# A two-layer hybrid decoder on one core: order of the recurrence's first two chunks, and constant products behind three norms

## The chip, the cores and the metric

The kernel runs on one core of one Trainium2 chip. The metric is the device time of one execution in microseconds (us), the lower the better.

## The reference, cut to what matters

```python
h = concatenate([meta_tokens, x])                      # 16 + 256 tokens, 1024 features, float32
h = layer_norm(ALPHA*h + sliding_window_attention(h))  # norm 0
h = layer_norm(ALPHA*h + swiglu(h))                    # norm 1 (dense feed-forward, 2816 hidden)
h = layer_norm(ALPHA*h + rwkv7_time_mix(h))            # norm 2
h = layer_norm(ALPHA*h + moe_swiglu(h))                # norm 3 (8 experts, 2 per token, 3584 hidden)
# in rwkv7_time_mix, 16 heads of 64, token by token:
sa = einsum('bhij,bhj->bhi', S, a_t)
S = S*w_t + sa[..., None]*b_t + v_t[..., None]*k_t
y = einsum('bhij,bhj->bhi', S, r_t)
```

## The kernel before

**Tiling.** Activations lie with the features on the 128 partitions (8 tiles of 128 features) and the 272 tokens along the free side. Weights stream from HBM as 394 slabs of 1 MB into a ring of seven; ScalarE rounds each slab (`w_hi`), VectorE keeps what is left (`w_lo`), and TensorE multiplies hi by hi, lo by hi and hi by lo (`products`, lines 565 to 589). Products of plain float32 operands go through TensorE in two passes, each with a weight load of its own, so that the profile counts two for one `pe.matmul`. Each engine runs a program of its own in a fixed order and waits on semaphores.

**The start.** TensorE makes the position biases (L627, three products of 33 rows), VectorE copies them, and then TensorE waits for `s_line` and for rounded inputs and multiplies the first slab (keys), the value slab and the first query slab.

**A norm** (`layer_norm`, on TensorE at line 606). TensorE sums the features over the partitions with `ones_d` (L611, L616), VectorE subtracts the mean (L1547), ScalarE squares (L1221), TensorE sums the squares (L620). Then VectorE (L1549), ScalarE (square root, L1223) and VectorE (reciprocal L1551, scaling L1553) follow one another, and ScalarE adds the bias (L1231, for norm 0 also L1227 for the rounded value, whose rest VectorE computes at L1564). TensorE has nothing to do from its last sum until the first normed tile is there. Behind norm 0 stands the dense feed-forward. Behind norm 1 stand VectorE's mixtures (L1651; one per tile for the gate, then two per tile for decay and `a`) and TensorE's low-rank products of them (L782, L788, then L815, L806, L809). Behind norm 2 stands the router (L1034), and then the transposes of the tokens (L1026).

**The recurrence** is computed in five chunks: chunk 0 has the 16 meta tokens, chunks 1 to 4 have 64 tokens each. In each chunk:
- `first`: products of `a` and `k` with `r` and `kk` (`with_r_kk`, L908), transposes of values, `b` and `k` (`transposed`, L917), one product per head (L889); VectorE masks them, GpSimd prepares `ttm`, ScalarE keeps `bk`.
- `level`: one step of doubling in the inverse of a triangular matrix, 3 levels in chunk 0 and 5 in the others. TensorE makes `u`, ScalarE copies it (`um`), TensorE makes `tu` and `tut`, VectorE adds them (`t+`). Everything goes by two halves of the heads (g = 0, 1). `u` stands in banks 0 and 1, `tu` and `tut` in banks 2 and 3, for every chunk alike. GpSimd masks one operand (`otm`) in one of two buffers, two levels ahead at most.
- `x`, `sa`, `y`, `s`: with the state `st` that the chunk before left.

`recurrence_order` (line 81) writes one list of these parts, which all engines follow. Before, it is: first 0, the three levels of chunk 0, then first 1, x 0, level 1.0, sa 0, level 1.1, s 0, levels 1.2, 1.3, 1.4, and from there for each chunk c its state parts in turn with first and levels of chunk c+1. A level's `u` waits for `t+` of the level before it; `first` of a chunk waits for the last `t+` of the chunk before. `dv` (line 925) is TensorE's wait for a named step of VectorE, ScalarE or GpSimd.

Of the kernel before, what the change touches and what calls it, by code (L numbers as in the profile page):

```python
# [25 lines left out]
P = 128  # L26
# [38 lines left out]
N_CH = 1 + SEQ // CH  # L65
# [15 lines left out]
def recurrence_order():  # L81

    def halves(names, c, i=0):
        return [(x, c, i, g) for x in names for g in range(2)]

    parts = {}  # L90
    for c in range(N_CH):
        more = ["bk"] if c < N_CH - 1 else []
        parts["first", c] = (halves(["b_ra", "k_ra", "l_v"] + more, c),
                             halves(["b_ra", "k_ra", "ttm0", "ttm", "tm0", "tm", "vnat"] + more, c))
        for i in range(len(levels_of(c))):
            both = ("tu", "tut") if i < len(levels_of(c)) - 1 else ("tut",)
            parts["level", c, i] = (halves(["u"], c, i) + [(x, c, i, g) for g in range(2) for x in both],
                                    halves(["otm", "um", "t+"], c, i))
        parts["x", c] = halves(["x"], c), halves(["xm"], c)
        parts["sa", c] = halves(["sa"], c), halves(["sam"], c)  # L100
        parts["y", c] = halves(["y"], c), halves(["y"], c)
        for i in range(2):
            parts[f"bonus{i}", c] = [("bonus", c, i, 0)], [("bonus", c, i, 0)]
        parts["s", c] = halves(["s"], c), halves(["st0", "st"], c)
    order = [("first", 0)] + [("level", 0, i) for i in range(len(levels_of(0)))]
    for c in range(N_CH):
        state = [("x", c), ("sa", c)] + ([("y", c)] if c else []) + ([("s", c)] if c < N_CH - 1 else [])
        if c == N_CH - 1:
            state[1:1], state[3:3] = [("bonus0", c)], [("bonus1", c)]
        ahead = []  # L110
        if c + 1 < N_CH:
            ahead = [("first", c + 1)] + [("level", c + 1, i) for i in range(len(levels_of(c + 1)))]
        while state or ahead:
            if ahead:
                order.append(ahead.pop(0))
            if state:
                order.append(state.pop(0))
    pe = [x for part in order for x in parts[part][0]]
    steps = [x for part in order for x in parts[part][1]]
    counts = [{x: n + 1 for n, x in enumerate(y)} for y in  # L120
              (pe, [x for x in steps if x[0] not in ON_SCALAR + ON_GPSIMD],
               [x for x in steps if x[0] in ON_SCALAR], [x for x in steps if x[0] in ON_GPSIMD])]
    return order, *counts
# [6 lines left out]
def levels_of(c):  # L130
    return [b for b in LEVELS if b < tokens_of(c)]
# [37 lines left out]
def build(nc, A, OUT):  # L169
    ctx = ExitStack()  # L170
    with ctx:
# [392 lines left out]
        def _(pe):  # L564
# [21 lines left out]
            def linear(base, outs, chunks, x_hi, x_lo, ready, kept=None, before_out=0, cols=slice(0, T)):  # L586


                for n in range(base, base + outs * chunks // TILES):
# [4 lines left out]
                    def before(i):  # L594
# [5 lines left out]
                        if m == 0:  # L600
# [2 lines left out]
                    products(n, n % 2, P, [(t, x_hi(k), x_lo(k), PS[:, m, cols], k == 0, k == chunks - 1)  # L603
                                           for t, m, k in tiles], before=before)

            def layer_norm(l):

                cols = columns_of(l)
                if l < 3:
                    pe.wait_ge(z_front[l], FRONT - 1)  # L610
                    mm = pe.matmul(PS[:, 0, cols], ones_d[:, :], sq[:, KC - 1, cols], start=True, stop=False)  # L611
                    if l == 0:
                        mm.then_inc(gu_free, 2)
                    for k in range(FRONT, KC):
                        pe.wait_ge(zsum[l], k + 1)
                        mm = pe.matmul(PS[:, 0, cols], ones_d[:, :], z[:, k, cols], start=False, stop=k == KC - 1)  # L616
                    mm.then_inc(ln_pe[l], 1)
                for k in range(KC):
                    pe.wait_ge(ln_act[l], k + 1)
                    mm = pe.matmul(PS[:, 1, cols], ones_d[:, :], sq[:, k, cols], start=k == 0, stop=k == KC - 1)  # L620
                mm.then_inc(ln_pe[l], 1)


            pe.wait_ge(s_attn, 32)
            for i in range(3):
                n = min(512, 2 * LINE - 512 * i)
                pe.matmul(PS[0:HEADS, i, 0:n], rbias[0:33, :], onehot[0:33, 512 * i:512 * i + n],  # L627
                          start=True, stop=True).then_inc(s_line_ps, 1)
            pe.wait_ge(s_line, 3)

            def before(t):
# [302 lines left out]
            for part, c, *level in order:  # L934
                n, q = tokens_of(c), c % 2
                last = len(levels_of(c)) - 1
                if part == "first":
                    A, B, K, V = (rows_of(x, c) for x in (kk, a_, k_, v_))
                    for g in range(2):
                        if c:  # L940
                            dv(g, "t+", c - 1, len(levels_of(c - 1)) - 1)
                        with_r_kk(a_, c, g, 0)
                    for g in range(2):
                        with_r_kk(k_, c, g, 2)
                    for g in range(2):
                        dv(g, "b_ra", c)
# [7 lines left out]
                elif part == "level":  # L954
                    i = level[0]
                    ttc = by_token(ttm[q], c, n)
                    for g in range(2):
                        dv(g, "otm", c, i)
                        if i:
                            dv(g, "t+", c, i - 1)  # L960
                        else:
                            dv(g, "vnat", c)
                        per_head(g, 0, n, n, (by_token(otm[levels % 2], c, n), by_token(tm[q], c, n)))
                    for g in range(2):
                        if i == 0:
# [3 lines left out]
                            per_head(g, 2, n, n, (ttc, by_token(um, c, n)))  # L969
                        per_head(g, 2, n, n, (by_token(um, c, n), ttc), col=256)  # L970
                    levels = levels + 1
                elif part == "x":
                    pairs = [(by_token(mak[q], c, n), by_token(vnat[q], c, CH))]
                    if c:
# [12 lines left out]
                elif part == "y":  # L987
                    pairs = [(by_token(sam, c, CH), by_token(mrb[q], c, n)),
                             (by_token(vnat[q], c, CH), by_token(mrk[q], c, n))]
                    if c:  # L990
                        pairs.append((state, by_feature(r_, c)))
                    for g in range(2):
                        dv(g, "sam", c)
                        if c < N_CH - 1:
                            dv(g, "bk", c)
                        per_head(g, 4, 64, n, *pairs)
                elif part[:-1] == "bonus":
                    i = int(part[-1])
                    pe.wait_ge(rk_set, N_CH - 1)
                    for g in range(2):  # L1000
                        if i:
                            dv(0, "bonus", c, 0)
                        else:
                            dv(g, "t+", c, last)
                    for m in range(4):
                        mm = pe.matmul(PS[:, m, TEXT], same_head[:, :], z[:, 4 * i + m, TEXT], start=True, stop=True)  # L1006
                    mm.then_inc(c_pe, 1)
                else:
                    for g in range(2):
                        per_head(g, 6, 64, CH, (by_token(bnat[q], c, CH), by_token(sam, c, CH)),  # L1010
                                 (by_token(knat[q], c, CH), by_token(vnat[q], c, CH)))

# [1133 lines left out]
```

## Time and profile before

| | |
|---|---|
| Median of 3 runs | 1667.61 us (1664.87 to 1669.52) |
| The profiled execution | 1664.0 us, span 1662.1 us |
| TensorE busy | 1602.5 us (96%), mean granted clock 0.983 of full |
| VectorE, ScalarE, GpSimd busy | 1292.2, 1000.7, 127.5 us |
| Data moved | 425.39 MB, 256 GB/s over the span |

How to read it: busy time is the sum over the whole span, in which the experts take roughly the last 1000 us. TensorE's granted clock is 1.00 at 2.4 GHz and 0.50 at 1.2 GHz. A matmul's duration holds its way through the array, so the distance between the starts of neighbours tells the rate, and a row of many ends some 0.2 to 0.4 us after its last start.

### The profile page before, as it was taken

The page shows a single profiled execution, that of the slowest core. Times are in us where ns is not written, and L with a number is a line of the kernel's source. Part 1 is how long each engine was busy: PE and PEld are TensorE (multiplying, and loading weights), DVE is VectorE, ACT ScalarE, POOL GpSimd, SP SyncE. Part 2 cuts the span into 40 slices and gives each one's busy share as a digit, 9 for nine tenths or more (in the row PEclk, how much of TensorE's full clock was granted, in tenths as well). Part 3 has the DMA queues.
Part 4 walks back from the last instruction along what each step waited for, and adds up shares of the span by engine and source line. Part 5 has one row for each costly group of instructions (what it writes and reads, how often), then busy time and mean ns, then how long its engine had stood idle before and what let it go on. Part 6 is the DMA issues. An engine that isn't in the chain of part 4 may idle for free.

```text
span 1662.1 us, 29746 instructions
## 1 busy us (share of the span) xinstructions
PE 1602.5 (96%) x12006; PEld 1262.6 (76%) x12006; DVE 1292.2 (78%) x1274; ACT 1000.7 (60%) x1043; POOL 127.5 (8%) x148
## 2 busy tenths in 40 slices
PE   7999999979999998999999999999999999999997
PEld 6679999949889976777776776776777777777775
DVE  4756554477834476798998998998998998998996
ACT  4755443336422234677777777777777777776774
POOL 3330001200035412000000000000000000000000
PEclk9999999989989998999999999999999999999999
DMA  9533446403300012599999999999999999999991
GB/s 261 203 120 140 170 172 244 175 26 132 123 3 4 4 39 98 212 371 372 360 362 373 356 373 373 355 365 377 355 369 368 360 370 371 358 368 371 359 370 55
DMA packets 60914, 425.39 MB, mean 256 GB/s; under 512 B 6999, under 2 KB 8135, under 8 KB 10104
## 3 DMA queue, kind: packets, MB, share of 16 engines
q1 hardware_dynamic: 58776, 416.52, 66.3%
q0 software_dynamic: 2016, 7.13, 1.7%
q8 instruction: 89, 1.46, 0.3%
q14 instruction: 33, 0.27, 0.0%
HBM read 422.28 MB, written 1.12 MB: 255 GB/s over the span
## 4 chain that ended last, share of the span: by engine, by line
PE 74%; DVE 2%; ACT 1%; issue 1%; POOL 0%; ACTq 0%; DVEq 0%
PE PS L569 56%; PE PS L889 6%; PE PS L570 5%; PE PS L1140 1%; PE PS L908 1%; PE PS L917 1%; PE PS L1070 1%; DVE arena L1514 1%; PE PS L620 0%; PE PS L1103 0%; PE PS L1104 0%; PE PS L1034 0%; PE PS L880 0%; PE PS L1006 0%; PE PS L823 0%
## 5 line engine op out<-in xcount | busy, mean ns | idle before, releaser
L1514 DVE TENSOR_TENSOR w_lo<-ring,w_hi 128x2048 fp32r<-128x2048 f32 x391 | 895.9, 2293 | 172.3 <-ACT w_hi L1441 86.1
L1441 ACT ACTIVATE w_hi<-ring 128x2048 fp32r<-128x2048 f32 x334 | 641.0, 1919 | 264.3 <-PE PS L569 239.0
L569 PE MATMUL PS<-w_hi,x_hi 128*96 128x512 f32 x896 | 353.8, 395 | 0.7 <-ACT x_hi L1433 0.7
L569 PE MATMUL PS<-w_hi,x_lo 128*96 128x512 f32 x896 | 352.5, 393 | 0.0
L569 PE MATMUL PS<-w_lo,x_hi 128*96 128x512 f32 x896 | 243.0, 392 | 0.0
L1207 ACT ACTIVATE w_hi<-ring 128x2048 fp32r<-128x2048 f32 x55 | 105.3, 1915 | 155.8 <-issue 83.2
L569 PEld LDWEIGHTS PS<-w_lo,x_hi 128*96 128x96 f32 x896 | 144.6, 161 | 62.1
L569 PEld LDWEIGHTS PS<-w_hi,x_lo 128*96 128x96 f32 x896 | 144.8, 162 | 58.3
L569 PEld LDWEIGHTS PS<-w_hi,x_hi 128*96 128x96 f32 x896 | 144.6, 161 | 58.0 <-ACT x_hi L1433 1.0
L569 PE MATMUL PS<-w_hi,hid_hi 128*96 128x512 f32 x444 | 175.1, 394 | 0.0
L569 PE MATMUL PS<-w_hi,hid_lo 128*96 128x512 f32 x444 | 174.5, 393 | 0.0
L569 PE MATMUL PS<-w_lo,hid_hi 128*96 128x512 f32 x444 | 120.8, 394 | 0.0
L889 PE MATMUL PS<-arena 64*64 64x64 f32 (+4 forms) x3296 | 103.8, 216 | 4.7 <-DVE arena L1514 1.3
L1404 ACT ACTIVATE arena<-PS 128x256 f32<-128x256 f32 (+2 forms) x82 | 31.9, 393 | 123.0 <-PE PS L889 70.3
L889 PEld LDWEIGHTS PS<-arena 64*64 64x64 f32 (+2 forms) x3296 | 98.0, 131 | 10.0 <-issue 3.9
L1514 DVE TENSOR_TENSOR arena<-arena,PS 128x272 f32<-128x272 f32 (+6 forms) x109 | 55.3, 509 | 62.4 <-PE PS L889 60.7
L570 PE MATMUL PS<-h_hi,w_hi 128*128 128x272 f32 x352 | 91.1, 292 | 4.6 <-DVE h_lo L1564 4.6
L569 PEld LDWEIGHTS PS<-w_lo,hid_hi 128*96 128x96 f32 x444 | 71.6, 161 | 31.4
L569 PEld LDWEIGHTS PS<-w_hi,hid_hi 128*96 128x96 f32 x444 | 71.5, 161 | 30.5
L569 PEld LDWEIGHTS PS<-w_hi,hid_lo 128*96 128x96 f32 x444 | 71.6, 161 | 30.4
L570 PE MATMUL PS<-h_lo,w_hi 128*128 128x272 f32 x352 | 90.8, 292 | 0.0
L1514 DVE TENSOR_TENSOR experts<-experts,PS 96x512 f32<-96x512 f32 (+1 forms) x113 | 76.0, 672 | 0.0
(284 smaller groups left out, 2038.3 us busy)
## 6 DMA issues: line engine op xcount, KB each, us to landing
ring<-in_slabs SPq DMA_DIRECT2D x394, 1024.0 KB, 4.9
arena<-in_lora POOLq DMA_DIRECT2D x1, 1152.0 KB, 5.6
h<-in_h SPq DMA_DIRECT2D x2, 544.0 KB, 5.1
arena<-bias_lines POOLq DMA_DIRECT2D x1, 1056.0 KB, 19.4
arena<-bias_lines POOLq DMA_DIRECT2D x1, 1040.0 KB, 24.3
ring<-in_slabs SPq DMA_DIRECT2D x4, 256.0 KB, 7.3
arena<-in_lora POOLq DMA_DIRECT2D x1, 1024.0 KB, 10.9
out<-h SPq DMA_DIRECT2D x4, 256.0 KB, 2.2
```

The costliest lines, as they stand in the source:

```text
L569: return pe.matmul(out, x, w, start=start, stop=stop) if tokens_stay else \
L570: pe.matmul(out, w, x, start=start, stop=stop)
L889: mm = pe.matmul(PS[64 * p:64 * p + n_out, b + g, at:at + width], lhsT(m, p), rhs(m, p), start=i == 0, stop=i == len(pairs) - 1)
L908: mm = pe.matmul(out[64 * p:64 * p + CH, :, 0:n], rows_of(x, c)(m, p), r_kk[64 * p:64 * p + 64, :, T * m + START[c]:T * m + START[c] + n], ...
L917: mm = pe.matmul(PS[64 * p:64 * p + CH, b + g, col + CH * (m % 4):col + CH * (m % 4 + 1)], x(m, p), masks[64 * p:64 * p + 64, MASKS.index( ...
L1070: mm = pe.matmul(PS[:, 2 * (j % 4) + i, 0:HALF], rows[:, t, P * k:P * k + P], pick[:, t, 4 * half:4 * half + 4, :].rearrange("p e c -> p ( ...
L1140: mm = pe.transpose(PS[:, 4 + g % 2, CAP * j:CAP * (j + 1)], hid_rows[0:CAP, g % 2, P * j:P * (j + 1)], eye[0:CAP, 0:CAP])
L1207: act.activation(w_hi[:, n % 2, :], ring[:, n % SLOTS, :], ACT.Copy).then_inc(hi_set, 1)
L1404: act.activation(out, rows, ACT.Copy).then_inc(c_act, 1)
L1441: act.activation(w_hi[:, n % 2, :], ring[:, n % SLOTS, :], ACT.Copy).then_inc(hi_set, 1)
L1514: tt = lambda o, a, b, op=ALU.mult: dve.tensor_tensor(out=o, in0=a, in1=b, op=op)
```

## The change

In `recurrence_order`, chunks 0 and 1 are prepared together: first 0, first 1, then the levels of both by turns, with x 0, sa 0 and s 0 further back. The rest of the list is as before. The waits follow it: first 1 waits for `vnat` and `bk` of chunk 0 instead of the last `t+`; the first level waits for `vnat` of chunk 1; every other level waits for `t+` of whatever level stands before it in the list; `s` waits for `sam`. In each chunk the products are the same as before.

Besides, TensorE gets products of constants whose result (bank 7) nobody reads: 16 behind norm 0, 28 behind norm 1 and 13 behind norm 2, each 128 x 128 by 128 columns in float32, and three of 33 rows, 128 x 256, between the bias products and the first slab.

```diff
-    order = [("first", 0)] + [("level", 0, i) for i in range(len(levels_of(0)))]
-    for c in range(N_CH):
+    order = [("first", 0), ("first", 1), ("level", 0, 0), ("level", 1, 0), ("x", 0), ("level", 0, 1), ("level", 1, 1),
+             ("level", 0, 2), ("level", 1, 2), ("sa", 0), ("level", 1, 3), ("s", 0), ("level", 1, 4)]
+    for c in range(1, N_CH):
...
+            def keep_clock(n):
+
+                for _ in range(n):
+                    pe.matmul(PS[:, 7, 0:P], same_head[:, :], ones_d[:, :], start=True, stop=True)
+
             def layer_norm(l):
...
                 mm.then_inc(ln_pe[l], 1)
+                if l < 3:
+                    keep_clock((16, 28, 13)[l])
...
+            for i in range(3):
+                pe.matmul(PS[:, 7, 0:256], onehot[0:33, 0:P], onehot[0:33, 0:256], start=True, stop=True)
             pe.wait_ge(s_line, 3)
...
                     for g in range(2):
-                        if c:
+                        if c == 1:
+                            dv(g, "vnat", 0)
+                        elif c:
                             dv(g, "t+", c - 1, len(levels_of(c - 1)) - 1)
                         with_r_kk(a_, c, g, 0)
                     for g in range(2):
+                        if c == 1:
+                            dv(g, "bk", 0)
                         with_r_kk(k_, c, g, 2)
...
                         dv(g, "otm", c, i)
-                        if i:
-                            dv(g, "t+", c, i - 1)
+                        if (c, i) == (0, 0):
+                            dv(g, "vnat", 1)
+                        elif i == 0 and c > 1:
+                            dv(g, "vnat", c)
                         else:
-                            dv(g, "vnat", c)
+                            dv(g, "t+", *last_level)
...
+                    last_level = c, i
...
                     for g in range(2):
+                        dv(g, "sam", c)
                         per_head(g, 6, 64, CH, (by_token(bnat[q], c, CH), by_token(sam, c, CH)),
```

## Rows read from the trace of the kernel before

**Rows 1.** The page: granted clock in 40 equal slices, in tenths of full.
```profile
PEclk9999999989989998999999999999999999999999
```
**Rows 2.** Timeline at the start: start us, duration, engine, line [idle before].
```profile
3.81 3.80 PE L627 MATMUL PS<-arena 33*16 33x512 f32 x6 [3.81 <-DMA arena<-in_onehot]
...
10.50 0.57 PE L570 MATMUL PS<-sq_rounded,w_hi 128*128 128x272 f32 x1 [2.89 <-DVE z_rounded L1514]
...
12.69 2.29 DVE L1514 TENSOR_TENSOR w_lo<-ring,w_hi 128x2048 fp32r<-128x2048 f32 x1 [1.63 <-ACT w_hi L1241]
...
15.99 2.16 PE L570 MATMUL PS<-sq_rounded,w_lo 128*128 128x272 f32 x16
```
**Rows 3.** Timeline around norm 0.
```profile
119.76 3.93 PE L620 MATMUL PS<-sq,ones_d 128*128 128x272 f32 x16 [0.99 <-ACT sq L1221]
...
128.30 0.56 PE L570 MATMUL PS<-h_hi,w_hi 128*128 128x272 f32 x1 [4.60 <-DVE h_lo L1564]
...
133.28 0.50 DVE L1564 SCALAR_TENSOR_TENSOR h_lo<-z,vec,h_hi 128x272 fp32r<-128x272 f32 x1 [0.17 <-ACT h_hi L1227]
...
134.54 2.17 PE L570 MATMUL PS<-h_hi,w_lo 128*128 128x272 f32 x16
```
**Rows 4.** Timeline behind norm 1; PEld is the weight load.
```profile
349.06 0.30 PEld L782 LDWEIGHTS PS<-arena 128*128 128x128 f32 x2 [0.44 <-DVE arena L1651]
...
350.29 0.30 PEld L782 LDWEIGHTS PS<-arena 128*128 128x128 f32 x2 [0.44 <-DVE arena L1651]
...
343.09 12.20 PE L782 MATMUL PS<-arena 128*128 128x272 f32 x32 [7.63 <-DVE arena L1651]
...
347.39 10.80 DVE L1651 SCALAR_TENSOR_TENSOR arena<-z,vec,h 128x272 f32<-128x272 f32 x26
355.22 3.89 PE L788 MATMUL PS<-arena 128*64 128x272 f32 x32
...
364.00 1.82 DVE L1661 COPY arena<-PS 128x272 f32<-128x272 f32 x4 [3.60 <-PE PS L809]
```
**Rows 5.** Windows behind norm 1: stretch, length, busy (x count) of five engines, PEclk.
```profile
347.00:349.00 2.00, 2.00 (x6) 0.64 (x4) 2.00 (x7) 0.00 (x0) 0.00 (x0) 0.71 0.03 8
```
**Rows 6.** Timeline behind norm 2.
```profile
648.42 5.30 PE L1034 MATMUL PS<-h,experts 128*8 128x256 f32 x16 [3.90 <-ACT h L1231]
...
654.51 1.64 PE L1026 MATMUL PS<-eye,h 128*128 128x128 f32 x13
```
**Rows 7.** Windows from the recurrence's beginning, columns as in rows 5.
```profile
457.40:464.20 6.80, 6.80 (x139) 6.68 (x137) 1.65 (x7) 0.66 (x2) 1.40 (x6) 0.50 0.01 2
464.20:467.60 3.40, 2.91 (x192) 2.64 (x185) 0.85 (x3) 1.21 (x5) 0.60 (x2) 1.00 0.02 5
467.60:474.40 6.80, 5.62 (x108) 5.26 (x104) 1.72 (x6) 0.45 (x2) 0.72 (x1) 0.50 0.01 2
```
**Rows 8.** Timeline of the recurrence's beginning.
```profile
464.03 0.58 PE L889 MATMUL PS<-arena 16*16 16x16 f32 x32
...
465.60 0.69 DVE L1514 TENSOR_TENSOR arena<-arena,PS 128x128 f32<-128x128 f32 x2 [3.80 <-PE PS L889]
...
467.32 0.69 DVE L1514 TENSOR_TENSOR arena<-arena,PS 128x128 f32<-128x128 f32 x2 [1.04 <-PE PS L889]
...
470.38 5.67 PE L908 MATMUL PS<-arena 64*64 64x128 f32 x64
...
476.94 2.97 POOL L543 TENSOR_TENSOR arena<-arena,spare 128x256 f32<-128x256 f32 x4
...
477.75 2.03 PE L917 MATMUL PS<-spare,arena 64*64 64x64 f32 x64
...
492.52 0.69 DVE L1514 TENSOR_TENSOR arena<-arena,PS 128x512 f32<-128x512 f32 x1 [1.15 <-PE PS L889]
...
495.94 0.69 DVE L1514 TENSOR_TENSOR arena<-arena,PS 128x512 f32<-128x512 f32 x1 [1.80 <-PE PS L889]
...
499.38 3.70 PE L908 MATMUL PS<-arena 64*64 64x128 f32 x64
```

## The prediction

> **What bounds the kernel now.** I read the page first, then the timeline at the four places that the diff touches, then windows with the granted clock. TensorE is busy 96% of the span; VectorE, the next, 1292.2 of 1662.1 us, 78%. So what counts is what TensorE loses in idle time, and what it does at the low clock. The slices of the granted clock dip in a few places only, all before the experts [rows 1]. The timeline shows that three dips lie behind norms: TensorE idles 4.60 us behind norm 0, 7.63 us behind norm 1 and 3.90 us behind norm 2 [rows 3, 4, 6]. Two more lie at the recurrence's beginning: 457.4 to 464.2 and 467.6 to 474.4, at 0.50 [rows 7]. The experts run at full clock with TensorE filled, and whatever is saved ahead of them lets their slabs be consumed, and so loaded, that much sooner: it stays saved.
>
> **Do the constant products fit?** The nearest row is a run of 13 passes of 128 columns, each with its weight load, in 1.64 us: 0.126 us a pass at most, 0.25 us a product of two passes [rows 6]. So 16 take 4.0 us of 4.60, 28 take 7.1 of 7.63, 13 take 3.3 of 3.90. They hang on no semaphore, the one that VectorE needs is given ahead of them, and they write a bank that has been read by then: no other engine is delayed. They cost nothing as long as the clock stays up; at the low clock see the rivals.
>
> **What a kept clock gives back at each place.**
>
> Start: the bias products end at 7.61 us and the first slab starts at 10.50 [rows 2]. Four passes of 512 columns and two of 62 took 3.80 us, 0.21 us per 128 columns, so that the three new products (six passes of 256) take 2.5 us and end near 10.1: they fit. The low part of the first slab starts at 15.99, while its operand is ready at 12.69 + 2.29 = 14.98 [rows 2]. A clock that is up at 10.50 could save that 1.0 us and no more. The six bias passes ran at the low rate to their end, though, and whether three more of such rows raise the clock no row shows. Between 0 and -1.0 I take -0.5.
>
> Norm 0: the first slab's 32 high products run from 128.30 to the low part at 134.54. But they wait, tile by tile, for VectorE, whose last `h_lo` ends at 133.28 + 0.50 = 133.78 [rows 3]. Four products, at 2.17/16 = 0.14 us or less, still follow it: 134.3 to 134.4 at any clock. The bound here is VectorE, and the clock gives -0.1 us.
>
> Norm 1: here TensorE is the slower one: by 347.39 VectorE has mixed six of the eight gate tiles, while TensorE still loads weights for them at 350.29. At the full clock the weight loads of one tile's four passes stand 350.29 - 349.06 = 1.23 us apart [rows 4]. Eight tiles take 9.9 us at full clock against 12.2 measured, since the clock was low until about 348.1 [rows 5]: -2.3 us. Is it hidden downstream? L788 would start at 352.9 instead of 355.22; VectorE's last mixture for decay and `a` is the 18th of the 26 that end at 358.19, so it ends at 347.39 + 18 x 0.415 = 354.9. L788 needs 3.89 us for eight tiles, 0.49 each, and would end at 356.8, behind the last mixture and its 0.5 us: it keeps the 2.3. Next, VectorE waits 3.60 us until 364.00 for the gate products [rows 4], so the saving passes it too. I take -2.3 us; 0 if the clock falls in the idle time that is left.
>
> Norm 2: the router's 16 passes took 5.30 us [rows 6]. At the full clock a pass of 256 columns costs 0.21 us, half of the 0.42 at the start, and the tiles come no slower than VectorE's mixtures of the same size, 10.80/26 = 0.42 us [rows 4]. Eight tiles take 8 x 0.43 + 0.2 = 3.6 us: -1.7 us. What follows (logits, transposes, ranks) is one serial chain with the engines waiting for each other, so it all moves up. Bounds 0 and -1.7.
>
> **The recurrence's beginning.** The number of products is unchanged. What changes is waiting, and clock.
>
> Waiting: a level of 16 tokens repeats every 467.32 - 465.60 = 1.72 us; its 96 passes are 1.2 us of work (32 of them in 0.58 us, less some 0.2 for the last one's way), so 0.5 us of waiting. A bare level of 64 tokens repeats every 495.94 - 492.52 = 3.42 us; 96 passes at (2.03 - 0.2)/64 = 0.028 us are 2.7 us, so 0.7 us of waiting [rows 8]. Taking turns does not hide these: since all levels share the banks, each `u` still waits for the `t+` just before it, of the other chunk. A pair costs 1.2 us of waiting either way. What does change is how many are bare. Before: levels 0.0, 0.1, 0.2 (0.5, 0.5, 0.3 into first 1), another 0.5 in level 0.0 where ScalarE copies `bk` first, and 1.2 and 1.3 at 0.7: 3.2 us. After: x 0, sa 0 and s 0 stand behind levels 1.0, 1.2, 1.3; bare are 0.0, 0.1, 0.2 at 0.5 and 1.1 at 0.7: 2.2 us. So -1.0 us. One more thing: TensorE was idle for 6.80 - 5.62 = 1.2 us around level 0.2 [rows 7], mostly in one standstill between two passes without any releaser. It may come again, so I leave it out of the sum (bounds of this term: -2.1 and +0.5).
>
> New queues: GpSimd now makes first 1's four `ttm` steps ahead of level 0.0's mask. Its last such step ended at 476.94 and the masks take 0.74 us each [rows 8], while first 1's products run to 479.7: the masks of both first levels are there before first 1 ends. `otm` has two buffers and is freed by the `u` two levels back, a full level of 2 us or more for 1.5 us of masking. `bk` 0 on ScalarE is needed one group of 32 passes into first 1. None of them is late.
>
> Clock: the second dip followed the stretch 464.2 to 467.6, which holds nothing but chunk 0's small levels [rows 7]. It made first 1's `with_r_kk` 5.67 us long against 3.70 for the same 64 passes at full clock in first 2 [rows 8]. In the new order dense parts (first 1, the 64-token levels) stand behind first 0 and between the small levels. I expect this dip to go: -2.0 us. The first dip begins 2 us behind TensorE's idle time ahead of the recurrence, which the change doesn't touch; I leave it. Bounds: +3 (one more dip of 6.8 us, at the same loss of somewhat under half) and -5 (both go).
>
> **Sum.** -0.5 - 0.1 - 2.3 - 1.7 - 1.0 - 2.0 = -7.6 us. The profiled execution took 1664.0 us, 3.6 under the median, so it would become 1656.4; on the median, 1667.6 - 7.6 = 1660.0.
>
> **Rivals.**
> (a) Constants don't hold the clock (it does not do what it says at the norms). For it: the bias passes at the start never got the full rate. Against: L620 also multiplies by `ones_d` and ran at 3.93/16 = 0.25 us a pass of 272 columns up to its end [rows 3], where the low clock would need 0.45. Left: -1.0 - 2.0 = -3.0: 1664.6.
> (b) The small levels still bring the clock down, now between the big ones, and only the norms gain. For it: where in such a pattern the clock is judged is chance. Then -0.5 - 0.1 - 2.3 - 1.7 - 1.0 = -5.6, less one new dip of about 2: 1664.0.
> (c) Both dips of the recurrence go, the standstill too, and the start gains in full: -1.0 - 0.1 - 2.3 - 1.7 - 2.1 - 5 = -12.2: 1655.4.
> (d) Slower: the constants themselves run at the low clock. Then a product costs 0.42 us (0.21 per 128 columns, [rows 2]): 6.7, 11.8 and 5.5 us where 4.60, 7.63 and 3.90 are free: +2.1 + 4.2 + 1.6 = +7.9 directly on TensorE's path, none of the gains at the norms, -3.0 from the recurrence: 1672.5. It decides from 0.29, 0.27 and 0.30 us a product. Against it: TensorE is at the full clock when they begin.
> (e) The weight load of each constant pass is not hidden. The row speaks against it: 13 passes with their loads came 0.126 us apart, one load or one stream of 128 columns and not the two after another [rows 6]. At about 0.12 + 0.11 us a pass, a product would cost 0.46 us: 7.4, 12.9, 6.0 us, +2.8 + 5.3 + 2.1 = +10.2, against -7.6: 1670.2. The Trainium skill, "TensorE: Matmul & The Clock Gate", Part 3 (packing small matmuls), says that a weight load overlaps a running matmul only when the two use different row groups, and all passes here use all 128 rows. By that rule alone (e) would be the forecast; the trace of before does not agree with it, at 0.126 us a pass.
>
> **How the numbers follow.** Forecast 0.53, (a) 0.12, (b) 0.15, (c) 0.14, (d) 0.03, (e) 0.03. The forecast's own range is 1656.5 to 1663 (start 0.5 either way, the dips' phase, and two us of scatter between executions, whose own spread is 4.7 us). The whole range takes in (a) and (b) above and most of (c) below: 1654 to 1666.5. A measurement of this kernel can tell about 0.3%, 5.0 us, from no change. The forecast is beyond it in about 85% of its cases, (c) always, (b) half, (a) in one of five: faster 0.70. Slower: most of (d) and half of (e): 0.04. The rest, 0.26, is within.
>
> **What the profile after would show.** Granted clock 1.00 behind the three norms; first slab behind norm 0 no shorter than 6.1 us to its low part; L782 near 9.9 us; L1034 near 3.6; idle time ahead of each of 0.6 to 1.7 us. No dip, or one, in the recurrence; small and big levels taking turns with waits of 0.5 and 0.7 us; about 3 us less from the first L908 to first 2. I am wrong if L782 is still above 11 us, if a constant product takes over 0.3 us, or if the recurrence has as many low microseconds as before.

## The result and the profile after

| | kernel before | changed kernel |
|---|---|---|
| Median, lowest to highest of 20 runs each on one chip | 1667.87 us (1663.95 to 1673.06) | 1665.04 us (1660.23 to 1666.52) |
| Ratio of the times | | 0.9978, 95% interval 0.9969 to 0.9987: -3.7 us (-5.2 to -2.2) |
| The profiled execution | 1664.0 us, span 1662.1 us | 1662.8 us, span 1660.9 us |

The change makes the kernel faster by 3.7 us, 0.22%, where 7.6 were forecast: less than the 0.3% that the prediction gave to a measurement, and resolved by 20 runs. (The ratio goes by all 40 runs; the two medians alone are 2.8 us apart.) What a single execution gains can't be read from two spans, since TensorE's clock falls at different places from one execution to the next. So the profile after is read place by place.

The page after: busy time of the engines, and the granted clock in slices, against [rows 1].

```profile
PE 1616.8 (97%) x12126; PEld 1277.9 (77%) x12126; DVE 1291.8 (78%) x1274; ACT 1000.8 (60%) x1043; POOL 127.3 (8%) x148
...
PEclk9999999999989999999999999999999999999999
```

TensorE has 14.3 us more busy time and 120 more passes: 114 passes behind the norms and 6 at the start. Of the three slices below 9 in [rows 1] one is left. What the slices don't show is where the short dips are; the windows further down do.

The timeline after, engine PE and where named DVE, with the columns of [rows 2]: the start, norm 0, norm 1, the recurrence's beginning, norm 2.

```profile
3.81 3.80 PE L635 MATMUL PS<-arena 33*16 33x512 f32 x6 [3.81 <-DMA arena<-in_onehot]
7.54 2.92 PE L638 MATMUL PS<-arena 33*128 33x256 f32 x6
...
16.50 2.17 PE L571 MATMUL PS<-sq_rounded,w_lo 128*128 128x272 f32 x16
...
125.45 3.73 PE L610 MATMUL PS<-ones_d,same_head 128*128 128x128 f32 x32
130.21 0.36 PE L571 MATMUL PS<-h_hi,w_hi 128*128 128x272 f32 x1 [1.03 <-DVE h_lo L1582]
...
135.19 0.50 DVE L1582 SCALAR_TENSOR_TENSOR h_lo<-z,vec,h_hi 128x272 fp32r<-128x272 f32 x1 [0.18 <-ACT h_hi L1245]
136.35 0.92 PE L571 MATMUL PS<-h_hi,w_lo 128*128 128x272 f32 x6
...
337.10 6.41 PE L610 MATMUL PS<-ones_d,same_head 128*128 128x128 f32 x56
344.90 9.89 PE L792 MATMUL PS<-arena 128*128 128x272 f32 x32 [1.38 <-DVE arena L1669]
354.72 3.89 PE L798 MATMUL PS<-arena 128*64 128x272 f32 x32
...
363.50 1.82 DVE L1679 COPY arena<-PS 128x272 f32<-128x272 f32 x4 [1.30 <-PE PS L819]
...
470.38 2.06 PE L927 MATMUL PS<-spare,arena 64*64 64x64 f32 x64
472.76 7.89 PE L899 MATMUL PS<-arena 16*16 16x16 f32 x256 [0.32 <-DVE arena L1844]
480.86 5.91 PE L899 MATMUL PS<-arena 16*16 16x16 f32 x176 [0.21 <-ACT arena L1422]
487.35 0.57 PE L899 MATMUL PS<-arena 16*16 16x16 f32 x32 [0.58 <-DVE arena L1532]
...
645.35 3.06 PE L610 MATMUL PS<-ones_d,same_head 128*128 128x128 f32 x26
649.42 3.61 PE L1052 MATMUL PS<-h,experts 128*8 128x256 f32 x16 [1.00 <-ACT h L1249]
653.83 1.64 PE L1044 MATMUL PS<-eye,h 128*128 128x128 f32 x13
```

At the start the three products (L638) fit, ending at 10.46, but the first slab's low part starts at 16.50 where it started at 15.99 [rows 2]. The window from 3.80 to 7.60 gives the granted clock as 1.00 although the passes in it go at half the rate (0.85 us for 512 columns), so up to some 14 us the rate is read from the distances between starts and not from the clock.

Behind norm 0 the slab goes from its first product to its low part in 136.35 - 130.21 = 6.14 us against 6.24 [rows 3]: VectorE's last `h_lo` sets it, and the clock gives 0.1 us.

Behind norm 1 the 56 constant passes take 6.41 us, 0.11 us a pass and 0.23 us a product, and fill all but 1.38 us of the 7.63 [rows 4]. The gate products (L792, L782 before) take 9.89 us against 12.20, and VectorE's wait ahead of its copy shrinks from 3.60 to 1.30 us, the same 2.3 us [rows 4]. Behind norm 2 the router (L1052, L1034 before) takes 3.61 us against 5.30 [rows 6].

In the recurrence a run is named by its first shape: the runs of L899 at 472.76 and 480.86 hold small and dense levels by turns, with short waits inside them.

Windows after, columns as in rows 5: first those that answer to [rows 5] and [rows 7], then three long stretches, attention from its scores to norm 0, the products from the recurrence's inputs to first 0, and first 0 to first 2.

```profile
347.00:349.00 2.00, 2.00 (x8) 0.73 (x6) 2.00 (x8) 0.00 (x0) 0.00 (x0) 1.00 0.00 0
458.40:465.20 6.80, 6.80 (x132) 6.80 (x129) 1.67 (x7) 0.63 (x2) 0.31 (x2) 0.50 0.02 5
465.20:475.40 10.20, 9.73 (x316) 9.44 (x314) 6.09 (x12) 2.31 (x6) 5.65 (x11) 1.00 0.01 2
475.40:478.80 3.40, 3.40 (x67) 3.29 (x65) 0.69 (x1) 0.66 (x2) 1.34 (x2) 0.50 0.03 5
478.80:482.30 3.50, 3.21 (x154) 2.96 (x152) 1.26 (x3) 1.00 (x4) 0.60 (x2) 0.99 0.02 5
482.30:485.70 3.40, 3.40 (x70) 3.40 (x68) 0.33 (x1) 0.77 (x2) 1.45 (x2) 0.50 0.03 5
...
36.01:118.81 82.80, 76.58 (x593) 62.39 (x594) 57.44 (x141) 51.67 (x174) 28.02 (x21) 0.96 0.49 164
371.98:456.30 84.32, 81.52 (x614) 77.36 (x613) 66.05 (x104) 46.76 (x72) 0.00 (x0) 0.98 0.35 126
456.30:500.06 43.76, 42.22 (x1216) 40.42 (x1217) 17.11 (x40) 8.87 (x24) 13.07 (x24) 0.84 0.01 3
```

Behind norm 1 the clock is 1.00 where it was 0.71. In the recurrence it is low for 6.80 + 3.40 + 3.40 = 13.6 us, as long as the 6.8 + 6.8 of before. The second dip has become two of 3.4 us, and TensorE is busy all through them, because dense levels of 64 tokens now stand behind the small ones: the dip falls on them. "Low" is short here and below for a granted clock of 0.50.

First 0 to first 2, the same passes in both kernels, takes 43.76 us against 499.38 - 455.29 = 44.09 (first 0 starts at 455.29 in the trace of before, first 2 at 499.38 [rows 8]): 0.3 us less, where 3.0 were forecast. And the 44.09 hold the standstill of 1.2 us [rows 7], which didn't come again: without it the new order takes 0.9 us more here than the old one. The two other stretches are ones that the change doesn't touch: attention took 82.80 us against 81.40 before, and from the recurrence's inputs to first 0 it is 84.32 against 82.81, each with one more dip of 3.4 us. So the profiled pair adds up thus: start +0.5, attention +1.4, norm 0 -0.1, norm 1 -2.3, ahead of the recurrence +1.5, recurrence -0.3, norm 2 -1.7, in sum -1.0 of the spans' -1.2. The timed ratio, over 20 runs, averages such dips.

### The profile page after: what moved, and what is told of

The parts are those of the page before. It is cut to its first block, busy times and chain, and to the rows that moved or that the text cites. A ratio compares the mean times of both kernels' runs of the same rounds, so it can differ in the third digit from the quotient of the medians.

```text
span 1660.9 us, 29986 instructions
## 1 busy us (share of the span) xinstructions
PE 1616.8 (97%) x12126; PEld 1277.9 (77%) x12126; DVE 1291.8 (78%) x1274; ACT 1000.8 (60%) x1043; POOL 127.3 (8%) x148
## 4 chain that ended last, share of the span: by engine, by line
PE 74%; DVE 2%; ACT 1%; issue 1%; POOL 0%; ACTq 0%; DVEq 0%
PE PS L570 56%; PE PS L899 6%; PE PS L571 5%; PE PS L1158 1%; PE PS L918 1%; PE PS L1088 1%; PE PS L927 1%; DVE arena L1532 1%; PE PS L626 0%; PE PS L1121 0%; PE PS L1122 0%; PE PS L890 0%; PE PS L1023 0%; PE PS L833 0%; PE PS L883 0%
## 5 line engine op out<-in xcount | busy, mean ns | idle before, releaser
L899 PE MATMUL PS<-arena 64*64 64x64 f32 (+4 forms) x3296 | 106.3, 219 | 4.0 <-DVE arena L1532 1.3
L899 PEld LDWEIGHTS PS<-arena 64*64 64x64 f32 (+2 forms) x3296 | 100.8, 134 | 9.1 <-issue 3.2
L1532 DVE TENSOR_TENSOR arena<-arena,PS 128x272 f32<-128x272 f32 (+6 forms) x109 | 55.3, 509 | 62.4 <-PE PS L899 60.6
```

The costliest lines, as they stand in the source:

```text
L899: mm = pe.matmul(PS[64 * p:64 * p + n_out, b + g, at:at + width], lhsT(m, p), rhs(m, p), start=i == 0, stop=i == len(pairs) - 1)
L1532: tt = lambda o, a, b, op=ALU.mult: dve.tensor_tensor(out=o, in0=a, in1=b, op=op)
```

## The experiments

Twelve kernels in three groups (e1 to e4, e5 to e8, e9 to e12); the kernels of a group ran on one chip, and a ratio is to the kernel before on that chip, with its 95% interval. "Stretch" is the time from first 0 to first 2 in the profiled execution, and each fence below is that window, with the columns of rows 5, where the text beside it doesn't say otherwise.

### Each part of the change alone

**e1_norms**: the kernel before with the constants behind the three norms only.

```diff
+                if l < 3:
+                    keep_clock((16, 28, 13)[l])
```

> The constant products behind the three norms alone; recurrence order and start as before. Theory A (the norms give what the profile after shows, -2.3 at norm 1 and -1.7 at norm 2, and the recurrence is what fell short): -4 us, ratio 0.9975. Theory B (the norms' gain is given back later, because every later stretch is judged anew by the clock): -1 to -2 us, ratio 0.999. In the profile both expect the gate products at 9.9 us and the router's at 3.6.

Measured: 1664.37 us against 1667.18, ratio 0.9983 (0.9971 to 0.9994), -2.8 us (-4.8 to -1.0).

```profile
462.45:504.31 41.86, 38.95 (x1217) 36.91 (x1218) 17.64 (x39) 8.86 (x24) 13.16 (x24) 0.92 0.01 4
```

The gate products take 9.89 us and the router 3.61 here too. From norm 1's sums to L788's products it is 23.9 us against 26.2 before. The -4.1 us that the three norms' terms give lie inside the interval, and so does the -2 of theory B, by which later dips take a part back. The time doesn't decide between the two; the clock of all the timed executions, in the part on why the prediction was wrong, speaks for theory A. The stretch, in the old order, is 41.86 us, 2.2 less than in the profile of before, with nothing changed in it.

**e2_order**: the new order and its waits only.

```diff
-                if l < 3:
-                    keep_clock((16, 28, 13)[l])
...
-            for i in range(3):
-                pe.matmul(PS[:, 7, 0:256], onehot[0:33, 0:P], onehot[0:33, 0:256], start=True, stop=True)
```

> The new order of the recurrence alone, no constant product anywhere. Theory A: waiting is about 1 us shorter, but the small levels bring the clock down as often as before: 0 to -1 us, ratio 0.9995 to 1.000. Theory B (the profiled execution after was unlucky in the recurrence, and the forecast's -3.0 holds on the average): -3 us, ratio 0.998.

Measured: 1668.98 us, ratio 1.0004 (0.9991 to 1.0017), +0.7 us (-1.5 to +2.8).

```profile
455.86:499.82 43.96, 42.44 (x1217) 40.52 (x1217) 17.11 (x40) 8.89 (x24) 13.08 (x24) 0.84 0.02 4
```

The forecast -3.0 us for the order is outside the interval. The gate products take 12.23 us and the router 5.30, as before: without constants the dips behind the norms are back.

**e3_start**: the kernel before with the three start products only.

```diff
+            for i in range(3):
+                pe.matmul(PS[:, 7, 0:256], onehot[0:33, 0:P], onehot[0:33, 0:256], start=True, stop=True)
             pe.wait_ge(s_line, 3)
```

> The three products of 33 rows at the start alone. Theory A: they don't raise the clock before the first slab, 0 us, ratio 1.000; the low part of the first slab starts at 16.0 to 16.5. Theory B: they do in some executions, -0.5 us on the average, and the low part starts at 15.0 in those.

Measured: 1667.21 us, ratio 1.0006 (0.9995 to 1.0018), +1.0 us (-0.8 to +3.0). The first slab's low part starts at 17.31.

```profile
463.21:504.70 41.49, 39.08 (x1216) 36.99 (x1218) 17.40 (x39) 8.85 (x24) 13.17 (x24) 0.92 0.02 4
```

**e4_no_start**: the changed kernel without them.

```diff
-            for i in range(3):
-                pe.matmul(PS[:, 7, 0:256], onehot[0:33, 0:P], onehot[0:33, 0:256], start=True, stop=True)
```

> The whole change without the three products at the start. Theory A: as the changed kernel, ratio 0.998 (-4 us). Theory B: 0.5 us slower than the changed kernel. The profile is a second sample of the clock in the recurrence: theory A expects 10 us or more at the low clock from its beginning to first 2, theory B expects 3 to 7.

Measured: 1663.82 us, ratio 0.9975 (0.9964 to 0.9986), -4.2 us (-6.0 to -2.3).

```profile
457.32:499.71 42.39, 40.77 (x1216) 38.89 (x1216) 17.09 (x40) 8.88 (x24) 13.02 (x24) 0.88 0.01 3
```

The start products show no gain: in none of the fourteen profiles, with or without them, does the low part start before 15.99. The timed intervals alone would still allow the 0.5 us that was forecast.

### Why the turns hide no waiting

**e5_own_wait**: the changed kernel, but `u` waits only for `t+` of its own chunk's last level; the wait for the level before it in the list, whose `tu` and `tut` lie in the same banks, moves behind `u`.

```diff
-                        else:
-                            dv(g, "t+", *last_level)
+                        elif i:
+                            dv(g, "t+", c, i - 1)
...
                         dv(g, "um", c, i)
+                        if levels:
+                            dv(g, "t+", *last_level)
```

> The changed kernel, with the wait on t+ of the level before in the list moved from ahead of u to ahead of tu, and u waiting for t+ of its own chunk only. Taking turns can then hide the round trip. Theory A (turns hide nothing as long as u waits for the other chunk): from first 0 to first 2 about 1.5 us less at the same low clock, ratio to before 0.997. Rival (TensorE is bound by its passes there, the waits are too short to matter): no change against the changed kernel, 0.998.

Measured: 1662.43 us against 1667.68, ratio 0.9966 (0.9950 to 0.9981), -5.7 us (-8.3 to -3.2).

```profile
457.93:498.05 40.12, 39.24 (x1217) 37.34 (x1217) 17.07 (x40) 8.85 (x24) 12.98 (x24) 0.91 0.02 4
```

This is, with e11, the shortest stretch of all kernels that compute everything. Its length alone doesn't tell, since the clock was low for 6.8 us in it and for 13.7 in the changed kernel's. The waits tell more. The stop of 0.58 us at 487.35 in the timeline after is gone: at that place the levels now go on as one run, to first 2.

```profile
479.33 18.65 PE L899 MATMUL PS<-arena 16*16 16x16 f32 x576 [0.21 <-ACT arena L1424]
```

Take as waiting distance each distance above 0.12 us between the starts of two neighbouring passes, those inside `with_r_kk` left out, since there some passes are that far apart at the low clock by themselves. (It holds the pass itself, some 0.03 us.) These distances add up to 4.4 us in the stretch, against 5.1 in the changed kernel. So the wait for the other chunk's `t+` is a part of why taking turns hid nothing. The intervals of this kernel and of the changed one (0.9969 to 0.9987) overlap.

### Constants in the small levels

**e6_small_held**: the changed kernel with one constant product behind `u` and two behind `tut` in each level of chunk 0, to see whether constants hold the clock there as behind the norms. `hold(n)` makes `n` products like those of `keep_clock`, in another part of bank 7.

```diff
                         per_head(g, 0, n, n, (by_token(otm[levels % 2], c, n), by_token(tm[q], c, n)))
+                    if c == 0:
+                        hold(1)
...
+                    if c == 0:
+                        hold(2)
                     levels = levels + 1
```

> The changed kernel with constant products in the waits of chunk 0's three levels: one behind u, two behind tut. Theory A (these levels bring the clock down wherever they stand): no dip, or one that begins ahead of them, between first 0 and first 2, and the stretch takes 41 us or less; ratio 0.9965. Rival (the dips there have another cause, such as the 64-row products): dips as before, stretch 42.5 to 44 us, ratio 0.998 or more.

Measured: 1664.68 us, ratio 0.9976 (0.9963 to 0.9989), -4.0 us (-6.2 to -1.8).

```profile
456.78:502.78 46.00, 45.02 (x1234) 42.79 (x1234) 17.05 (x40) 8.87 (x24) 13.12 (x24) 0.85 0.02 4
```

**e8_old_order_held**: the same in the old order, with the norms' constants.

> The order of before, the constant products behind the norms, and those in the waits of chunk 0's levels. It tells the order from the clock: with the clock held in both, the new order should be ahead by the waiting alone, 0.7 to 1 us (theory A); if the order brings nothing, both take the same from first 0 to first 2.

Measured: 1667.04 us, ratio 0.9994 (0.9984 to 1.0004), -1.0 us (-2.7 to +0.7).

```profile
454.18:501.50 47.32, 46.03 (x1235) 43.24 (x1236) 17.28 (x39) 8.79 (x24) 13.13 (x24) 0.82 0.02 3
```

In these two profiles constants don't hold the clock. It is low for 13.7 us in e6's stretch, as in the changed kernel's, and for 17.1 in e8's, more than in any other, and the two stretches, 46.0 and 47.3 us, are the longest of all: longer than either expectation of e6 had it. Nine products at 0.23 us are 2.1 us, and there is no long idle time for them to lie in: e8 gains 1.8 us less than e1, from which it differs by nothing else. That difference is no more than their intervals allow to chance, but it has the size of the products' own time. Against e8 on the same chip, e6 is 3.2 us faster in the means (95% interval, by resampling the runs, 1.4 to 5.2). The two differ in the order and in the start products. So with constants in the small levels the new order is the better one, where without them e2 shows no gain; what makes that difference stays open.

**e7_idle_held**: e6 with constants in two more places where TensorE is idle, six ahead of the recurrence and nine in the group norm.

```diff
+            pe.wait_ge(pre_dve, PRE["wc"])
+            hold(6)
             pe.wait_ge(r_kept, 8)
...
+                hold(9)
                 pe.wait_ge(gn_dve, GN_ROOT)
```

> As the one with the small levels held, and besides 6 constant products in TensorE's idle time ahead of the recurrence and 9 in the one inside the group norm. Theory A: the dips that begin at the recurrence's beginning and at 608 to 612 go too; another -1 to -3 us, ratio 0.995 to 0.996. Rival (a dip that goes here comes back at the next thin stretch): as without them.

Measured: 1662.01 us, ratio 0.9960 (0.9945 to 0.9975), -6.7 us (-9.2 to -4.2).

```profile
457.41:500.21 42.80, 41.82 (x1234) 39.67 (x1235) 17.06 (x40) 8.90 (x24) 13.12 (x24) 0.92 0.02 4
```

The median is 2.7 us under e6's on the same chip, with intervals that overlap. A dip of 6.8 us still comes ahead of the recurrence (85.99 us from its inputs to first 0, clock 0.96), but it says nothing on the six products, which stand at 455.63, behind it. TensorE is busy all through this dip, and it begins in a run of passes of 16 rows:

```profile
437.14 3.59 PE L845 MATMUL PS<-rstd,spare 16*128 16x272 f32 x12
439.40:446.20 6.80, 6.80 (x29) 6.19 (x28) 5.42 (x9) 0.00 (x0) 0.00 (x0) 0.50 0.44 154
```

The same dip, 6.8 us long and some 17 to 18 us ahead of first 0, comes in seven of the fourteen profiles; in the trace of before the same passes run at 1.00. Behind the group norm the nine products may do something: the clock is low there for 3.4 us in e7 and e11, and for 6.8 to 13.7 in the twelve other profiles. Behind the router it is then low for 6.8 us in these two, where the nine others with constants behind the norms have 3.4.

### Are the small levels the cause?

These two leave a part of the computation out: chunk 0's levels 0.1 and 0.2, that is, two of the three doublings of its inverse. All else is computed.

**e9_one_small_new**: the changed kernel without them.

```diff
-    return [b for b in LEVELS if b < tokens_of(c)]
+    return [b for b in LEVELS if b < tokens_of(c)][:5 if c else 1]
...
-             ("level", 0, 2), ("level", 1, 2), ("sa", 0), ("level", 1, 3), ("s", 0), ("level", 1, 4)]
+             ("level", 1, 2), ("sa", 0), ("level", 1, 3), ("s", 0), ("level", 1, 4)]
```

> The changed kernel without levels 0.1 and 0.2 (two of chunk 0's three levels are left out of the computation). Theory A (the small levels bring the clock down wherever they stand): only the dip after level 0.0 is left, the one that began at 480.8 to 482.3 goes, so between first 0 and first 2 at most 7 us low. Rival (the dips come from the idle time ahead of the recurrence or from the 64-row products): two or three dips as before. Time: about 3.5 us for the work left out, and another 1.5 in theory A.

Measured: 1657.2 us against 1668.03, ratio 0.9942 (0.9922 to 0.9961), -9.7 us (-13.0 to -6.5).

```profile
454.54:493.49 38.95, 38.04 (x1024) 36.40 (x1024) 15.95 (x36) 8.21 (x20) 11.80 (x20) 0.87 0.01 3
...
473.80:477.20 3.40, 3.40 (x64) 3.40 (x64) 0.69 (x1) 0.31 (x1) 0.92 (x2) 0.50 0.00 0
480.80:482.30 1.50, 1.41 (x44) 1.21 (x38) 1.25 (x2) 0.06 (x1) 0.01 (x1) 1.00 0.00 0
```

**e10_one_small_old**: the old order with the norms' constants, without them.

> The old order with the constant products behind the norms, again without levels 0.1 and 0.2. In theory A the dip that began between 467 and 473 in every profile of the old order goes, since the levels no longer stand in a row; in the rival it stays. The standstill of 1.2 to 1.9 us, seen in level 0.2 of the old order, tells by its place whether it hangs on that level or on the count of instructions before it.

Measured: 1657.39 us, ratio 0.9936 (0.9916 to 0.9955), -10.7 us (-14.0 to -7.5). The first line is the stretch from the recurrence's inputs to first 0.

```profile
371.61:457.52 85.91, 83.12 (x615) 78.81 (x613) 66.06 (x104) 46.77 (x72) 0.00 (x0) 0.96 0.35 123
457.52:491.95 34.43, 33.27 (x1024) 31.70 (x1026) 16.04 (x35) 7.94 (x20) 12.18 (x20) 1.00 0.02 4
```

In e10 the clock stays at 1.00 through the whole stretch: the only profile in which it does. It has no standstill either, so it doesn't tell what that hangs on. In e9 the dip of 6.8 us that begins in first 0 is there, as in the changed kernel, and one of 3.4 us is left behind the one small level, 19.3 us after first 0, with TensorE busy all through it; 26.3 us after first 0, where the changed kernel has its next dip (482.30 - 456.30 = 26.0), it is 1.00. That is 10.2 us low in e9's stretch, where its expectation allowed 7 at most if the small levels are the cause: the dip that was named went, the total did not come down as far. What the two levels cost beyond their own work: two of 1.72 us [rows 8] are 3.4 us, the norms are 4.1, together 7.5 us of e10's 10.7. About 3 us remain, with an uncertainty as large. e9 and e12, which is the changed kernel on the same chip, differ by the two levels alone: 5.7 us in the means (3.9 to 7.5), so 2.3 beyond the levels' own 3.4.

### The combination, and the changed kernel again

**e11_combined**: the norms' constants, the new order with e5's wait, e7's six and nine constants; no start products, none in the small levels.

```diff
-            for i in range(3):
-                pe.matmul(PS[:, 7, 0:256], onehot[0:33, 0:P], onehot[0:33, 0:256], start=True, stop=True)
...
+                hold(9)
...
+            hold(6)
...
-                            dv(g, "t+", *last_level)
+                        elif i:
+                            dv(g, "t+", c, i - 1)
```

> The best parts together: constants behind the norms, the new order with u waiting for its own chunk only, 6 constants ahead of the recurrence and 9 inside the group norm, none at the start. If the gains add: ratio 0.995 (-8 us). If the clock gives each back elsewhere: 0.997.

Measured: 1659.73 us (1657.14 to 1663.13), ratio 0.9951 (0.9934 to 0.9969), -8.2 us (-11.0 to -5.2).

```profile
460.72:500.72 40.00, 39.12 (x1216) 37.46 (x1216) 17.11 (x40) 8.88 (x24) 13.06 (x24) 0.91 0.02 4
```

**e12_changed_again**: the changed kernel as it is, on the chip of e9 to e11.

> The changed kernel once more, beside the combined one on the same chip: 0.9978 within its interval. Another sample of the clock: about 10 to 14 us low between first 0 and first 2, no standstill above 1 us.

Measured: 1663.56 us, ratio 0.9969 (0.9955 to 0.9983), -5.2 us (-7.5 to -2.8). The first line is attention from its scores to norm 0.

```profile
36.37:123.54 87.17, 82.06 (x592) 65.67 (x593) 56.43 (x141) 51.66 (x174) 27.99 (x21) 0.88 0.46 156
462.61:503.91 41.30, 38.06 (x1216) 35.99 (x1217) 17.10 (x40) 8.87 (x24) 13.05 (x24) 0.96 0.01 4
```

In e12's stretch the clock was low for 3.4 us, where 10 to 14 were expected, and one standstill of 1.5 us stood in it, where none above 1 us was expected. e11's ratio is the one that was expected if the gains add, 0.995. The combination beats the kernel before clearly, and the changed kernel by 3.8 us in the medians of one chip. Run against run the difference is 3.5 us in the means, with an interval of 1.4 to 5.6, from 8 and 12 runs. Which of its parts brings that isn't shown.

## Why the prediction was wrong, step by step

The time, 1665.0 us on a before of 1667.9, is inside the range on record; the size was not: half of the forecast 7.6 us came.

**The norms: right in mechanism and size.** Forecast -0.1, -2.3 and -1.7; the rows of the profile after say -0.10, -2.3 and -1.7 (from the router's start to the transposes 3.55 us against 5.23). The same two durations, 9.89 and 3.61 us, stand in each of the eleven profiles with constants behind the norms (9.90 once); without them the gate products took 12.20 (before), 12.23 (e2) and 11.48 us (e3). That L788's end would fall behind VectorE's last mixture and so keep the saving held too: the whole 2.3 us is in VectorE's shortened wait. e1 (-2.8) and e4 (-4.2) time this sum of 4.1.

**The recurrence's clock: the step that failed.** "I expect this dip to go: -2.0 us." It did not: 13.6 us low before and after, the third of the signs by which the prediction called itself wrong. Dense parts between the small levels don't keep the clock up; they are what then runs at the low one. What a dip costs on dense work is seen in `first`, 5.67 us against 3.70 [rows 8]; that a small level, which waits for 0.5 of its 1.72 us, would lose less is an argument, and no row measures it. It is rival (b), which I gave 0.15. The first evidence is the table of low microseconds from the recurrence's inputs to first 2, worked out from each window's length and clock; at least 6.8 us are low there in every profile:

| order, levels in chunk 0 | low us, one profile each |
|---|---|
| old, three | 13.7 (before), 13.6 (e1), 10.2 (e3) |
| new, three | 17.1 (after), 13.7 (e2), 17.0 (e4), 10.2 (e12) |
| old, one | 6.8 (e10) |
| new, one | 10.2 (e9) |

This table alone doesn't settle it: e9's 10.2 stands in two profiles with three small levels as well. But every timed execution has its span and its mean granted clock on record, and span x (1 - clock) x 2 is the time that it spent low, over the whole kernel (good to some 2 us in one execution, as the clock has three decimals):

| kernel | executions | low us, mean |
|---|---|---|
| before, on the chips of e1 to e12 | 89 | 60.6 |
| e2, the new order alone | 12 | 63.4 |
| e1, the norms' constants in the old order | 12 | 43.2 |
| the changed kernel, with e4 and e12 | 44 | 42.7 |
| e6, e8, constants in the small levels | 12, 12 | 38.5, 45.3 |
| e7, e11, constants in other idle times | 7, 8 | 33.7, 36.5 |
| e9, e10, two small levels left out | 6, 7 | 36.4, 36.0 |

The order alone changes nothing: e2 against before on its chip is +2.1 us low (95% interval, by resampling, -2.0 to +5.9), where a gain of 2.0 us by the clock, at the prediction's loss of somewhat under half, needs over 4 us less. The norms' constants take 18 us of low time away (13 to 23), about the 20.5 of the three dips behind norms in the trace of before, so that no large part of it comes back elsewhere. Leaving out two small levels takes away 6.6 us (3.0 to 10.0, e9 and e10 against e1, the changed kernel, e4 and e12), as much as two dips of 3.4. So the small levels do cost low time, in either order. What in them brings the clock down, their short waits or their passes of 16 rows, isn't shown: e9 and e10 take both away together, and the dip in e7 ahead of the recurrence begins among passes of 16 rows with no wait at all.

**The recurrence's waiting: missed, -1.0 forecast, 0 measured.** Leaving out the one standstill of before (1.2 us), the waiting distances of TensorE in the stretch, as defined at e5, come to 5.1 us before and 5.1 us after. I counted bare levels and missed what the new order puts in their place. Level 0.0 now waits for chunk 1's `vnat`, VectorE's last step for first 1, which was off the path before (0.32 us by the row at 472.76, 0.54 from the start of one pass to that of the next), and one half of `u` of level 0.2 waits for the other chunk's `t+`, 0.75 us between starts at 486.6. These eat what x 0, sa 0 and s 0 cover. The sums of the other profiles say the same: 4.9 and 5.3 in the old order (e1, e3), 5.3, 5.6 and 5.5 in the new (e2, e4, e12).

Of the kernels that compute everything only e5 and e11, where `u` doesn't wait for the other chunk, come lower: 4.4 and 3.9.

**The start: -0.5 forecast, nothing seen.** The bounds held 0, and the low part starts no earlier in e3 or in the trace after. Behind 6.7 us of passes of 33 rows, from 3.81 to 10.46, the first slab's passes still start 0.23 us apart until 14.6 and then 0.13; in the trace of before the change comes at 13.6. So these passes did not raise the clock before the slab's own products had run for some microseconds; the six bias passes at the low rate to their end had said as much.

**The sum.** -4.1 for the norms and 0 for the rest is -4.1 against the measured -3.7 (-5.2 to -2.2). Of the 3.9 us between forecast and result, 3.0 are the recurrence and 0.5 the start; 0.4 is within the interval.

**The rivals.** (a) fell: the clock is 1.00 behind the constants. (c) fell with the dips. (d) and (e) fell by one row: 56 passes in 6.41 us, where (d) needed 0.21 us a pass and (e) 0.23. The rule of the Trainium skill, "TensorE: Matmul & The Clock Gate", Part 3 (packing small matmuls), cited at (e), that a weight load overlaps a matmul only on other row groups, does not hold for these float32 passes on all 128 rows: they come 0.11 us apart, loads included. (b) is what happened in kind, with the start at 0 and the waiting at 0 besides. That its sum, -3.6 us, is the measured -3.7 is luck: it counts 1.5 us of gains that didn't come and a new dip of 2 us that didn't come either.

**Open.** Why the clock's dips come where they do, and what TensorE's standstill of 1.2 to 1.9 us is (1.2 in before and e3, 1.9 in e1, 1.5 in e12, none after): no row names a releaser for it. What in the small levels brings the clock down. Why e6 is ahead of e8, when the order alone gains nothing. Which part of e11 puts it ahead of the changed kernel.

## What to carry to other kernels

Constant products in a long idle time (4 to 8 us here) are worth their work where TensorE itself is the slower engine behind it: look first at which engine sets the pace there, since norm 0 gave 0.1 us and norm 1 2.3 for the same trick. The dips at short, scattered products were not cured here by putting dense work between them; price the dense work at the low clock before you put it there. And when two chains take turns to hide their waits, list each wait that the turns add (shared banks, the other chain's last preparation) and not only those that they cover.

## What the runs showed of the hardware that was not expected

**Dips wander between executions of identical code.** Attention up to norm 0 holds the same instructions in all kernels. It took 81.4 us before, 87.1 in e1 and 87.2 in e12, with clocks of 0.98, 0.88 and 0.88. The row of e12 stands above, beside its stretch.

That is 5.8 us in one place, more than the whole change brings, and one profile can't judge a change of this size by its span: e1's span, 1667.8 us, was longer than that of before, and its median shorter.

**Holding with constants works in a long wait and not among short ones.** 56 passes in 7.6 us of waiting held the clock in every profile that has them; 18 spread over three small levels did not in either order, in one profile each. Over all timed executions e6, with these 18, is low for 38.5 us against the changed kernel's 42.7, an interval of -9 to +1, so that a small effect isn't excluded.
